# Other PSUM banks, later sigmoids and an earlier subtraction at the ends of the first two mixers

### What does this kernel compute?

```python
y_a = nsa_mixer(q_a, kc_a, vc_a, ks_a, vs_a, kw_a, vw_a, g_a, ...)   # 8 heads: compressed, selected, window
y_b = moba_mixer(q_b, k_b, v_b, ...)                                 # 8 heads
gate_a, gate_b = jnp.split(jax.nn.sigmoid(g_br), 2, axis=-1)
merged = gate_a * (y_a @ w_up_nsa[l]) + gate_b * (y_b @ w_up_moba[l])
x = x + g_m * (merged @ w_out[l])
```

### What was edited?

The second group of sigmoids of the branch gates moves behind the copy of head 22's turned probabilities, and the sigmoid of the last stored part, with the table load after it, two pieces further on. `w_up_nsa` takes banks 4 and 5 for its first group and `ATT` for its second. The turned values of the MoBA heads go to `FILL` (first half) and to 4 and 5 (second half), and the late columns of the adaptive vectors to `FILL`. VectorE's `y_lo` of the NSA outputs comes before its two pieces of `beside` in step 22, no longer behind them.

```diff
@@ ScalarE, beside
-                            if n == 1 and k == 3 and i == 3:
-                                act.wait_ge(*at(("copied", ("gbr", l, 5))))
-                                run(br_gates[:, 1, 0:4], br_gates[:, 1, 0:4], ACT.Sigmoid,
-                                    "act_step")
-                                for q in (6, 7):
-                                    job = ("gbr", l, q)
-                                    act.wait_ge(*at(("full", job)))
-                                    run(br_e[:, 2 * q:2 * q + 2, :],
-                                        psum[:, tally.bank(job), :].rearrange(
-                                            "p (c s) -> p c s", s=S), ACT.Sigmoid, "act_gates",
-                                        ("free", job), *([("gates", l, 1)] if q == 7 else []))
-                                run(br_gates[:, 0], br_gates[:, 0], ACT.Sigmoid, "act_gates",
-                                    ("gates", l, 0))
-                                act.preload_act_table_set(EXP_LN)
...
                 for g in range(2):
                     for k in range(4):
                         if g == 0 and k == 0:
+                            for q in (6, 7):
+                                job = ("gbr", l, q)
+                                act.wait_ge(*at(("full", job)))
+                                run(br_e[:, 2 * q:2 * q + 2, :],
+                                    psum[:, tally.bank(job), :].rearrange(
+                                        "p (c s) -> p c s", s=S), ACT.Sigmoid, "act_gates",
+                                    ("free", job))
+                            act.wait_ge(*at(("copied", ("gbr", l, 5))))
+                            run(br_gates[:, 0], br_gates[:, 0], ACT.Sigmoid, "act_gates",
+                                ("gates", l, 0))
                             splits.until((("gbr", l), 3, 1), 2)
+                        if g == 0 and k == 2:
+                            run(br_gates[:, 1, 0:4], br_gates[:, 1, 0:4], ACT.Sigmoid,
+                                "act_gates", ("gates", l, 1))
+                            act.preload_act_table_set(EXP_LN)
@@ TensorE, beside, w_up_nsa
-                                              if g == 0 else None, pool=FILL)
+                                              if g == 0 else None, pool=((4, 5), ATT)[g])
@@ TensorE, moba_turn
-                           [("y", ("moba", l, j))], (4, 5))
+                           [("y", ("moba", l, j))], (FILL, (4, 5))[j])
@@ TensorE, first_block
-                        ada_cols(*pending.pop(0), SIDE if i < 10 else (4, 5))
+                        ada_cols(*pending.pop(0), SIDE if i < 10 else (4, 5) if i < 20 else FILL)
@@ VectorE, first_block
+                    if i == 22:
+                        for j in range(2):
+                            y_lo(("tr y", l, 0, j), 2 * j, y_mix)
                     if i:
                         for _ in range(UNITS):
                             next(more, None)
...
-                    if i == 22:
-                        for j in range(2):
-                            y_lo(("tr y", l, 0, j), 2 * j, y_mix)
```

### Where does the old version spend its time?

How to read it: one execution, slowest core, us unless ns; L and a number is a source line. 1 busy time by engine, 2 the same in 40 slices (tenths; PEclk the granted TensorE clock), 3 DMA queues, 4 the chain that set the end, 5 groups by cost and what they waited for, 6 DMA issues and landing times. The chain is left out here.

```text
span 2047.0 us, 32169 instructions
## 1 busy us (share of the span) xinstructions
PE 1998.6 (98%) x12934; PEld 1775.0 (87%) x12934; DVE 1465.8 (72%) x2326; ACT 1093.2 (53%) x1732; POOL 23.6 (1%) x46
## 2 busy tenths in 40 slices
PE   7999999999999999999999999999999999999999
PEld 4889898898788988898888779888898899899888
DVE  7887778867786686567766676677667757767774
ACT  3555545535656455545545656655455536855552
POOL 1001000000010000000000000000000000000000
PEclk9999999999999999999999999999999999999999
DMA  9455458856455466555556324355555554235554
GB/s 353 157 205 196 167 181 275 273 207 187 145 201 211 147 224 206 185 186 185 186 190 201 125 102 144 130 187 187 186 177 187 186 181 137 93 124 163 187 175 134
DMA packets 266212, 372.23 MB, mean 182 GB/s; under 512 B 8400, under 2 KB 160336, under 8 KB 266064
## 3 DMA queue, kind: packets, MB, share of 16 engines
q1 hardware_dynamic: 264736, 368.91, 54.2%
q10 hardware_dynamic: 1328, 1.26, 0.2%
HBM read 369.09 MB, written 1.05 MB: 181 GB/s over the span
## 5 line engine op out<-in xcount | busy, mean ns | idle before, releaser
L2302 DVE TENSOR_TENSOR parts<-ring,parts 128x2048 fp32r<-128x2048 f32 (+2 forms) x304 | 675.8, 2223 | 396.1 <-ACT parts L721 395.4
L721 ACT ACTIVATE parts<-ring 128x2048 fp32r<-128x2048 f32 (+2 forms) x304 | 565.5, 1860 | 560.9 <-PE psum L1513 317.0
L1513 PE MATMUL psum<-h,parts 128*128 128x512 f32 x1920 | 675.9, 397 | 0.0
L1511 PE MATMUL psum<-h,parts 128*128 128x256 f32 x1920 | 539.0, 281 | 0.7 <-DVE parts L2302 0.5
L1513 PEld LDWEIGHTS psum<-h,parts 128*128 128x128 f32 x1920 | 360.6, 188 | 87.0
L1511 PEld LDWEIGHTS psum<-h,parts 128*128 128x128 f32 x1920 | 362.3, 189 | 2.5 <-DVE parts L2302 2.3
L1505 PE MATMUL psum<-h,parts 128*128 128x256 f32 (+1 forms) x2088 | 265.0, 285 | 4.5 <-DVE h L2311 2.0
L1505 PEld LDWEIGHTS psum<-h,parts 128*128 128x128 f32 (+1 forms) x2088 | 253.9, 190 | 7.3 <-issue 5.0
L1505 PE MATMUL psum<-parts,h 128*128 128x512 f32 (+1 forms) x864 | 204.9, 388 | 5.2 <-DVE h L2311 2.9
L1505 PE MATMUL psum<-hid_hl,parts 128*128 128x256 f32 x1584 | 189.4, 281 | 0.8 <-DVE parts L2302 0.6
L1505 PEld LDWEIGHTS psum<-hid_hl,parts 128*128 128x128 f32 x1584 | 188.0, 188 | 2.4 <-DVE parts L2302 2.4
(11 more groups left out here) (265 smaller groups left out, 2116.7 us busy)
## 6 DMA issues: line engine op xcount, KB each, us to landing
ring<-in_w_ffn_in SPq DMA_DIRECT2D x88, 512.0 KB, 4.8
ring<-in_ffn_w_gate SPq DMA_DIRECT2D x88, 512.0 KB, 3.7
ring<-in_ffn_w_up SPq DMA_DIRECT2D x88, 512.0 KB, 4.7
ring<-in_w_ada SPq DMA_DIRECT2D x43, 1024.0 KB, 5.4
ring<-in_w_in SPq DMA_DIRECT2D x36, 1024.0 KB, 5.0
ring<-in_ffn_w_down SPq DMA_DIRECT2D x32, 1024.0 KB, 4.9
ring<-in_w_ffn_out SPq DMA_DIRECT2D x16, 1024.0 KB, 5.1
ring<-in_ffn_w_down SPq DMA_DIRECT2D x16, 768.0 KB, 4.5
```

Of the source, the lines that this page charges most:

```text
L721: act.activation(out, in_, func, **kw).then_inc(*sig(name, *keys))
L1511: pe.matmul(bank[:, 0:S], wt_hl[1], act[:, 0, :], start=start, stop=False, skip_group_check=True)
L1513: return pe.matmul(bank.rearrange("p (a s) -> p a s", a=2), wt_hl[0], act, start=False, stop=stop, skip_group_check=True)
L2302: dve.tensor_tensor(out, a, b, op).then_inc(*sig(name, *keys))
```

### How long did it take before?

| | before |
|---|---|
| time, median of 3 runs | 2048.15 us (2047.8 to 2048.61) |
| the profiled execution: its own time, its span | 2048.88 us, 2047.0 us |
| TensorE (PE) busy | 1998.6 us, 98% of the span |
| VectorE (DVE) busy | 1465.8 us, 72% |
| ScalarE (ACT) busy | 1093.2 us, 53% |
| granted TensorE clock | 0.998 |
| DMA, mean | 182 GB/s |

### Did it help?

Change in run time: -0.17%.

The changed kernel takes 2044.68 us, median of 22 runs (2042.94 to 2046.68), against 2048.24 us for the kernel before in the same rounds (22 runs, 2046.37 to 2051.04). The ratio is 0.9983, 95% interval 0.9977 to 0.9989: 3.6 us less by the medians, 2.3 to 4.7 us by the interval. The profiled execution took 2046.68 us, its span 2044.9 us; it is the slowest of the 22, with one of the lowest mean granted clocks (0.997, where the 22 lie between 0.997 and 0.999).

What follows compares the result with a forecast made beforehand. TensorE, busy 98% of the span, was taken as the bound; 3.4 us won less some 1.9 us given back a mixer, 3.0 us in both, gave 2048.15 - 3.0 = 2045.1 us, range 2042.0 to 2047.8 us.

Steps and rivals of the forecast that it cites:

- The removed waits: TensorE at the ends of the two first mixers: waits of 2.0, 0.8 and 0.6 us go, 3.4 us a mixer.
- The new wait: Head 22's turning on TensorE: waits about 1.4 us, as VectorE stands 2.1 to 2.2 us for ScalarE's copy.
- A few tenths for banks 4 and 5: Up projection at the mixer's end: its new banks come free only after VectorE's next output, losing a few tenths more.
- ScalarE's chain: Starts later but loses a table load and one sigmoid, so the next weight split comes about as now, just meeting TensorE.
- 1.5 us won a mixer: Ends of the two first mixers: 3.4 us won less some 1.9 us given back, 3.0 us in both.

### Why the prediction came out right, and where a step missed

The prediction was 2045.1 us and the measurement is 2044.68 us. The measured gain of 3.6 us (2.3 to 4.7) comes from TensorE's waits at the ends of the two first mixers: 6.7 us of them were removed, 3.5 us of new ones came in their place, and the difference is 3.2 us.

- **The removed waits.** It held that other banks and the earlier subtraction would remove a wait of 2.0 us for a bank under the sigmoids, one of 0.8 us for products that VectorE still had to read, and one of 0.6 us for a bank of turned values, 3.4 us a mixer. All three are gone. With the banks alone in the kernel before, the time fell by 2.7 us (ratio 0.9986, 0.9977 to 0.9995); with the later sigmoids as well, by 6.5 us. The Trainium skill's page "Perfetto Trace Analysis", in its part on optimizing tensor performance, asks that independent matmul groups rotate through different PSUM banks, so that the reading of one overlaps the next. The trace agrees: with the two groups of the up projection on banks 4, 5 and 0, 1, the 2.0 us wait and the 0.8 us wait are gone.
- **The new wait.** It held that VectorE, moved ahead, would stand 2.1 to 2.2 us for ScalarE's copy, read head 23's scores as much later, and hold up the turning of head 22, which takes those scores' bank, by about 1.4 us. Measured: 2.12 us, 2.20 us later, and 1.52 us in the first mixer; 1.70 us in the second. That the subtraction's place is the cause was tested both ways. With the subtraction alone put back in the changed kernel, the time is 2041.34 us, 6.5 us under the kernel before, and the wait is gone from the trace. With the subtraction alone moved, the kernel before gets 6.5 us slower. One part of the change thus takes back about half of what the others win.
- **A few tenths for banks 4 and 5.** It held that these banks come free only after VectorE's next output, which would cost TensorE a few tenths of a us more. Measured 0.33 us in the first mixer and nothing in the second.
- **ScalarE's chain.** It held that the next weight split would come when it did and just meet TensorE. The low half that the up projection's second group needs is written from 222.62 to 224.91 (from 222.80 before), and that group waits for nothing. It begins at 226.87 in the profiled execution, delayed by the clock; in the run with 12 idle matmuls in the new wait, at full clock, it begins at 225.30, 0.4 us behind the end of the split. With the subtraction put back it begins at 224.00, 0.15 us behind that end: with the waits gone, this split would be the next to hold TensorE up. The Trainium skill's page "ScalarE: Activation LUTs", in "What ACT_TABLE_LOAD costs", gives 1283 ns for a table load and some 1380 ns of draining with it. The trace shows 1.28 us for the load; the sigmoid behind it starts 0.01 us after its end and the load 0.02 us after the activation ahead of it, so nothing of the second figure shows here.
- **The step that missed in the profiled execution: "1.5 us won a mixer".** The sum took the clock as given. In the profiled execution, the slowest of the 22, the granted clock fell to half behind the new wait, 24 products took 4.60 and 4.45 us instead of 3.1 us, and the two mixers won only about 0.2 and 0.5 us (the up projection behind the attention begins at 233.84 us instead of 234.01 in the first; in the second it begins 2.3 us earlier, but TensorE came to the end of that mixer 1.8 us earlier already). Another 1.6 us of the difference between the two traces come from 24 products at 516 us that the change does not touch: they ran at half clock in the profiled execution of the kernel before and at full clock in that of the changed kernel. Over many runs the clock cancels: the mean granted clock is 0.9980 over 22 runs of the changed kernel and 0.9980 over 21 runs of the kernel before (on the experiments' chip), about 4 us of lost full-speed time in each. Span times clock, averaged over the same runs, is 3.1 us less in the changed kernel, which is what the waits give. That the clock costs both kernels the same was no part of the forecast, and to that extent the total came out right by luck: with the subtraction put back the clock was 0.9990, some 2 us less lost.

So the forecast of the waits held, and one pair of profiles would have put the gain in the wrong place.

### What carries over to other kernels?

When an instruction is moved ahead on an in-order engine, look first at when its own input is ready: here VectorE stood 2.12 us for a copy, and what queued behind it, the reading of a bank that TensorE needed next, cost more than the move won. Judge the parts of a change apart: of this change's three parts the banks and the later sigmoids are worth 6.5 us together, and the earlier subtraction costs about 3 us of it. Where a pair of traces differs by one or two us, compare the granted clock by stretches before a wait is blamed or praised.

### What did the runs show of the hardware?

- The granted clock can fall to 1.2 GHz behind waits shorter than 2 us between stretches of dense work: it did behind 1.52 and 0.33 us of waiting, little more than 1 us apart, in the first mixer of the changed kernel, and did not behind one wait of 1.98 us at the same place in the kernel before. Nor does a wait settle it: behind the same wait of 0.64 us near 516 us, the clock fell in the one profiled execution and stayed up in the other (24 products in 7.30 and 5.71 us). The Trainium skill's page "TensorE: Matmul & The Clock Gate", in Part 1, says that the gate's timing runs free of the kernel and that its effect varies from run to run; the runs agree, with mean clocks from 0.997 to 0.999 over the 22 runs of one kernel.
- With twelve idle matmuls inside the wait, 1.48 us of work, the clock stayed at full level in both mixers of the one profiled execution, at no cost in time that could be seen: the products behind them began 0.04 us earlier. As such falls come and go between executions, that one execution does not show that the idle matmuls held the clock up; over ten runs the time moved by 0.5 us, which is not clear of noise.
